# The inverse square roots of seven norms in a hybrid decoder layer: one GpSimd power each in place of ScalarE's root and VectorE's reciprocal and Newton pass

## The diff under test

The power is x to -0.5, with the exponent read from a column that holds -0.5. GpSimd does it in its own program at the step of each norm; ScalarE's roots, VectorE's reciprocals and Newton passes go. Two waits are put in place of the order that the roots gave: ScalarE waits for the sum of squares of the retention sample before it overwrites the same tile, and VectorE waits for ScalarE's copy of the first keys before its shuffle.

```diff
@@ names of the tiles @@
-    ones = sb("ones", [P, 1])
+    ones, minus_half = sb("ones", [P, 1]), sb("minus_half", [P, 1])
...
@@ the helper of VectorE @@
-    def dve_rsqrt(dve, v, y, z, root_no):
-
-        dve.wait_ge(root_ready, root_no)
-        dstep.done(nc.vector.reciprocal(y, y))
-        dstep.wait(dve)
-        dstep.done(nc.vector.tensor_tensor(z, y, y, ALU.mult))
-        dstep.wait(dve)
-        dstep.done(nc.vector.tensor_tensor(z, z, v, ALU.mult))
-        dstep.wait(dve)
-        dstep.done(nc.vector.tensor_scalar(z, z, -0.5, 1.5, ALU.mult, ALU.add))
-        dstep.wait(dve)
-        return nc.vector.tensor_tensor(y, y, z, ALU.mult)
-
     ROOTS = ["norm", "oN", "saO", "rN", "rsO", "hN", "fN"]
     ROOTS.sort(key=lambda kind: AT[kind, 0])
     root_no = lambda kind: ROOTS.index(kind) + 1
+    root_of = {"norm": (tok_var, rstd_tok, tok_ready), "oN": (head_var, head_rstd, head_ready),
+               "saO": (smp_var, smp_rstd, smp_ready), "rN": (ret_var, ret_rstd, ret_ready),
+               "rsO": (rso_var, rso_rstd, rso_ready), "hN": (var2, rstd2, last_ready), "fN": (var2, rstd2, last_ready)}
...
@@ ScalarE, first norm (the six others go alike) @@
             nc.scalar.copy(thirds(kt[:, 0, :]), wide_thirds(("ka", 0))).then_inc(kt_raw, 1)
-            act.wait_ge(var_ready, root_no("norm"))
-            nc.scalar.activation(rstd_tok[:, :], tok_var[:, :], ACT.Sqrt).then_inc(root_ready, 1)
...
@@ ScalarE, retention norm spread @@
             wide_is_full(act, key)
+            act.wait_ge(rso_summed, 1)
             nc.scalar.copy(rr[:, :, :].rearrange("p h n -> p (h n)"), wide(key)[:, 0, :]).then_inc(free_wide(key), 1)
...
@@ VectorE, first norm @@
             dve.sem_inc(var_ready, 1)
-            dve_rsqrt(dve, tok_var[:, :], rstd_tok[:, :], tok_new[:, :], root_no("norm")).then_inc(tok_ready, 1)
             dve.wait_ge(tok_ready, 1)
...
-            wide_is_full(dve, ("ka", 0))
+            dve.wait_ge(kt_raw, 1)
...
@@ VectorE, norm of the heads @@
             dve.sem_inc(var_ready, 1)
-            dve_rsqrt(dve, head_var[:, :], head_rstd[:, :], head_new[:, :], root_no("oN")).then_inc(head_ready, 1)
             dve.wait_ge(head_ready, 1)
...
@@ VectorE, the two norms of the end @@
             dve.sem_inc(var_ready, 1)
-            dve_rsqrt(dve, var2[:, :], rstd2[:, :], new2[:, :], root_no(kind)).then_inc(last_ready, 1)
...
@@ GpSimd @@
             g.memset(ones[:, :], 1.0)
+            g.memset(minus_half[:, :], -0.5)
...
+        def root(kind):
+            var, rstd_, ready = root_of[kind]
+            pool.wait_ge(var_ready, root_no(kind))
+            g.tensor_tensor(rstd_[:, :], var[:, :], minus_half[:, :].to_broadcast([P, var.shape[1]]), ALU.pow).then_inc(ready, 1)
...
+        steps.update({kind: lambda _, kind=kind: root(kind) for kind in ROOTS})
```

More of the change, by code:

```diff
@@ L311, in hybrid_layer @@
     con.update({name: table[:, TABLE_AT[name]:TABLE_AT[name] + w] for name, w in TABLE.items()})
-    ones = sb("ones", [P, 1])
+    ones, minus_half = sb("ones", [P, 1]), sb("minus_half", [P, 1])
     rstd_own = sb("rstd_own", [P, NO])
[L315 to L319, removed]
+    rstd_tok, tok_var = (sb(name, [P, NB + 1]) for name in ("rstd_tok", "tok_var"))
+    head_sum, head_rstd, head_var = (sb(name, [P, DH]) for name in ("head_sum", "head_rstd", "head_var"))
+    smp_sum, smp_rstd, smp_var = (sb(name, [P, 2]) for name in ("smp_sum", "smp_rstd", "smp_var"))
+    rso_sum, rso_rstd, rso_var = (sb(name, [P, 1]) for name in ("rso_sum", "rso_rstd", "rso_var"))
+    ret_rstd, ret_var = (sb(name, [P, RH]) for name in ("ret_rstd", "ret_var"))
     ret_scale = sb("ret_scale", [P, RH, NB])
@@ L355, in hybrid_layer @@
     set_up, spread = sem("set_up"), sem("spread")
-    var_ready, root_ready = sem("var_ready"), sem("root_ready")
+    var_ready = sem("var_ready")
     tok_ready, rstd_ready, head_ready, smp_ready, rso_ready, ret_ready, last_ready = (
@@ L1004, in out_heads @@
                                  accum_out=head_sum[:, h:h + 1]).then_inc(free_single(key), 1)
-        def head_norm(_):
-            act.wait_ge(var_ready, root_no("oN"))
-            nc.scalar.activation(head_rstd[:, :], head_var[:, :], ACT.Sqrt).then_inc(root_ready, 1)
         def turn_heads(_):
@@ L1087, in sample_out @@
             last.then_inc(os_summed, 1)
-            act.wait_ge(var_ready, root_no("saO"))
-            nc.scalar.activation(smp_rstd[:, :], smp_var[:, :], ACT.Sqrt).then_inc(root_ready, 1)
         def turn_sample_out(_):
@@ L1124, in sample_ret_out @@
                                  accum_out=rso_sum[:, :]).then_inc(rso_summed, 1)
[L1125 to L1130, removed]
         def spread_ret(_):
@@ L1140, in merge_out @@
             nc.scalar.activation(h_sq[:, f, :], h1[:, f, :], ACT.Square).then_inc(h_squared, 1)
-        def hidden_norm(_):
-            act.wait_ge(var_ready, root_no("hN"))
-            nc.scalar.activation(rstd2[:, :], var2[:, :], ACT.Sqrt).then_inc(root_ready, 1)
         def gate_sigmoid(n):
@@ L1154, in down @@
             nc.scalar.activation(h_sq[:, f, :], y_t[:, f, :], ACT.Square).then_inc(y_squared, 1)
-        def final_norm(_):
-            act.wait_ge(var_ready, root_no("fN"))
-            nc.scalar.activation(rstd2[:, :], var2[:, :], ACT.Sqrt).then_inc(root_ready, 1)
         steps = {"k01": first_keys, "norm": norm, "bc": spread_rstd, "sv": sample_values, "va": va, "S": exps, "T": turned,
-                 "O": out_heads, "oN": head_norm, "aT": turn_heads, "sc": ret_scores, "X": weighed, "sig": sigmoids,
+                 "O": out_heads, "aT": turn_heads, "sc": ret_scores, "X": weighed, "sig": sigmoids,
                  "saK": sample_keys, "saS": sample_exps, "vT": new_values, "saT": sample_turned, "saO": sample_out,
                  "saX": turn_sample_out, "rV": ret_values, "rG": ret_squares, "rK": ret_keys, "rsO": sample_ret_out,
-                 "rN": ret_norm, "rB": spread_ret, "wo": merge_out, "hN": hidden_norm, "gv": gate_sigmoid, "down": down,
-                 "fN": final_norm}
+                 "rB": spread_ret, "wo": merge_out, "gv": gate_sigmoid, "down": down}
         for at_, (kind, i) in enumerate(SCHEDULE):
@@ L1447, in sample_out @@
             dve.sem_inc(var_ready, 1)
-            dve_rsqrt(dve, smp_var[:, :], smp_rstd[:, :], smp_new[:, :], root_no("saO")).then_inc(smp_ready, 1)
             dve.wait_ge(smp_ready, 1)
@@ L1463, in ret_norm @@
             dve.sem_inc(var_ready, 1)
-            dve_rsqrt(dve, ret_var[:, :], ret_rstd[:, :], ret_new[:, :], root_no("rN")).then_inc(ret_ready, 1)
         def sample_ret_out(_):
@@ L1475, in sample_ret_out @@
             dve.sem_inc(var_ready, 1)
-            dve_rsqrt(dve, rso_var[:, :], rso_rstd[:, :], rso_new[:, :], root_no("rsO")).then_inc(rso_ready, 1)
             dve.wait_ge(rso_ready, 1)
```

## The program it belongs to

```python
def rms_norm(x, g):
    xf = x.astype(F32)
    y = xf * lax.rsqrt(jnp.mean(xf * xf, axis=-1, keepdims=True) + NORM_EPS)
    return (y * g.astype(F32)).astype(x.dtype)
...
xn = rms_norm(hp, norm_mix_g[l])                     # D_MODEL = 1024
qa, ka, va, qr, kr, vr, gr, g_a, g_b = project_in(xn, w_in[l], pos_p)
oa = diff_attn_prompt(qa, ka, va, lam)               # 8 heads, values of 128
s_p, orr = retention_prompt(qr, kr, vr, log_gamma)   # 4 heads, values of 512
hp = hp + merge_out(oa, orr, gr, g_a, g_b, ...)      # rms_plain of oa and of orr, gates, w_pa, w_pb, w_o
hp = hp + swiglu(rms_norm(hp, norm_ffn_g[l]), w_gu[l], w_down[l])
...
y_prompt = rms_norm(hp, norm_final_g)
```

## Baseline

| what | value |
|---|---|
| time before, median of 3 | 920.62 us (920.18 to 958.2) |
| span of the profiled execution, slowest core (core 1) | 941.3 us |
| cores 2 to 7 in the same execution | 914.5 to 917.7 us, granted clock 0.928 to 0.932 |
| cores 0 and 1 | 941.1 and 941.3 us, clock 0.903 and 0.898 |
| busy, core 1 | PE 805.9 us (86%), DVE 260.5 (28%), ACT 170.9 (18%), POOL 173.1 (18%) |
| chain that ended last, core 1 | PE 77%, DVE 11%, POOL 4%, issue 4%, ACT 2%, DMA 1% |

### One profiled run, no edit

The page is one execution under the profiler, slowest core; times in us unless marked ns, Lnnn a source line. Parts: engine busy times, 40 slices in busy tenths (PEclk is TensorE's granted clock), DMA queues, the critical chain, the costliest instruction groups (busy, mean ns, idle before and its releaser), DMA issues.

```text
span 941.3 us, 13323 instructions; the slowest of 8 cores (914.5 to 941.3 us)
## 1 busy us (share of the span) xinstructions
PE 805.9 (86%) x5762; PEld 766.1 (81%) x5762; DVE 260.5 (28%) x443; ACT 170.9 (18%) x310; POOL 173.1 (18%) x181
## 2 busy tenths in 40 slices
PE   5959856994599459989989997999989999999995
PEld 5949746983599359879879996998788889999995
DVE  4540433034202521344442333011214221211102
ACT  5311130113011201230201001454210002100001
POOL 5060123002310231011312105511000000122200
PEclk9978977997799778989989997999988888889998
DMA  7550400051004100661222313604976658888950
GB/s 241 203 176 32 140 26 1 2 167 45 1 1 154 59 1 1 189 201 38 97 90 69 112 52 100 220 1 131 331 235 186 188 176 263 257 240 244 286 164 24
DMA packets 39002, 121.01 MB, mean 129 GB/s; under 512 B 5280, under 2 KB 9504, under 8 KB 38688
## 3 DMA queue, kind: packets, MB, share of 16 engines
q1 hardware_dynamic: 37792, 115.96, 39.6%
q0 software_dynamic: 1152, 4.19, 1.4%
HBM read 116.11 MB, written 4.03 MB: 128 GB/s over the span
## 4 chain that ended last, share of the span: by engine, by line
PE 77%; DVE 11%; POOL 4%; issue 4%; ACT 2%; DMA 1%; DVEq 0%; SPq 0%; POOLq 0%; ACTq 0%
PE psum L480 23%; PE psum L517 20%; PE psum L623 10%; PE psum L872 8%; PE psum L698 5%; DVE s_sb L1316 2%; PE psum L674 2%; PE psum L635 2%; PE psum L654 2%; PE psum L644 2%; POOL w_l L469 2%; DVE s_sb L1300 1%; PE psum L837 1%; DVE swap L1255 1%; DMA raw<-in_w_ka 1%
## 5 line engine op out<-in xcount | busy, mean ns | idle before, releaser
L517 PE MATMUL psum<-x_hl,w_h 128*128 128x344 f32 x768 | 148.5, 330 | 44.8 <-POOL w_l L469 33.0
L517 PEld LDWEIGHTS psum<-x_hl,w_h 128*128 128x128 f32 x768 | 129.8, 196 | 45.7 <-issue 33.5
L480 PEld LDWEIGHTS psum<-x_own,raw 128*128 128x128 f32 x768 | 104.5, 212 | 21.5 <-DVE rq_raw L1343 8.8
L480 PE MATMUL psum<-x_own,raw 128*128 128x136 f32 x768 | 108.9, 304 | 13.1 <-DVE rq_raw L1343 8.2
L623 PE MATMUL psum<-w_h,x_hl 128*128 128x256 f32 x512 | 92.3, 284 | 0.0
L517 PE MATMUL psum<-x_hl,w_l 128*128 128x344 f32 x384 | 83.3, 326 | 0.0
L623 PEld LDWEIGHTS psum<-w_h,x_hl 128*128 128x128 f32 x512 | 79.6, 191 | 0.0
L623 PE MATMUL psum<-w_l,x_hl 128*128 128x256 f32 x256 | 72.3, 282 | 0.0
L469 POOL TENSOR_TENSOR w_l<-raw,w_h 128x1024 fp32r<-128x1024 f32 x19 | 45.8, 2417 | 127.3 <-ACT w_h L463 127.3
L517 PEld LDWEIGHTS psum<-x_hl,w_l 128*128 128x128 f32 x384 | 66.7, 195 | 0.0
L1605 POOL TENSOR_TENSOR swap<-swap,tables 128x1032 f32<-128x1032 f32 x8 | 20.0, 2495 | 191.5 <-DVEq L1257 165.0
(11 more groups left out here) (276 smaller groups left out, 1081.3 us busy)
## 6 DMA issues: line engine op xcount, KB each, us to landing
raw<-in_w_gu SPq DMA_DIRECT2D x26, 512.0 KB, 5.0
more<-in_w_gu SPq DMA_DIRECT2D x18, 512.0 KB, 5.3
raw<-in_w_gr SPq DMA_DIRECT2D x16, 512.0 KB, 6.9
raw<-in_w_gate SPq DMA_DIRECT2D x16, 512.0 KB, 4.8
more<-in_w_down SPq DMA_DIRECT2D x12, 512.0 KB, 5.5
raw<-in_w_vr SPq DMA_DIRECT2D x10, 512.0 KB, 10.9
raw<-in_w_down SPq DMA_DIRECT2D x10, 512.0 KB, 5.5
x_raw<-in_x_t SPq DMA_DIRECT2D x8, 516.0 KB, 11.2
```

Of the source, the lines that this page charges most:

```text
L480: last = pe.matmul(out, block_of(n, k), moving(k), start=k == 0, stop=k == KD - 1)
L517: last = pe.matmul(wide_thirds(key)[:, c, :], w[:, k, :], x_hl[:, k, part, c * C3:(c + 1) * C3], start=k == 0 and j == 0, stop=k == KD - 1 ...
```

## Measured

Slower: a run takes 4.0% more time than it did.

The changed kernel takes 957.11 and 957.99 us, against 920.18 and 920.62 us before. The ratio is 1.0404 with a 95% interval of [1.0359, 1.0448], so the kernel is slower by 4%, about 37 us. In other executions of either kernel, some cores were granted a lower clock and the time was some 20 to 40 us longer; those are left out of the comparison.

The account below looks back on a forecast made before the run. The prediction took TensorE to bound the kernel and summed 920.6 - 0.6 (last norm) - 0.8 (heads' norm) - 0.3 (four small norms) to about 919 us. Its range was 915.5 to 927 us.

Parts of the forecast that it names:

- The bound: Whole kernel: TensorE bounds it with 77% of the last-ending chain; shorter norms count only where TensorE or the end waits.
- The size of the power: GpSimd's power of 128x136: taken as 2 us, four times its 0.47 us multiply, plus 0.1 us for the semaphore.
- The last norm: End of kernel, wholly on the path: power replaces 2.75 us of root, reciprocal and Newton pass, giving back some 0.6 us.
- The norm ahead of the FFN: Ahead of the FFN: hidden while the power stays under about 3.8 us, as eight banks allow five tiles, 4.7 us.
- The norm of the heads: Heads' norm, 8 columns, delaying TensorE: power of 0.5 us replaces a chain of about 1.4 us, gaining 0.8 us.
- the five were to gain 1.1 us together: Small norms: 0.8 us from the heads' norm, 0.3 us from the four of first input, sample and retention.
- The other side: GpSimd's power as a long loop per column: 9.4 us, end 6.7 us later, TensorE stall 5.6 us, about 932 us; slower by over 2%: 0.06.

## Looking back

### Why the prediction was wrong

- **The bound.** It said that TensorE bounds the kernel and that a norm counts only where TensorE or the end of the kernel waits for it. That held. Up to the squares ahead of the FFN, with five norms moved by then, the changed kernel had lost little: its eight cores began them at 785.2 us on the mean, and the six cores of before whose clock was not lowered at 783.9. Some 35 of the 37 us came behind that point.
- **The size of the power: this step failed.** No row of the kernel before showed a power, and GpSimd's power was taken as 2 us for 128x136, four times GpSimd's multiply of 0.47 us. It takes 22.05 us, 47 times the multiply: about 0.39 us and 0.159 us for each column. The whole outcome follows from this one term. It is the main cause of the measured 37 us: with the two norms of 136 columns put back on ScalarE and VectorE, and the five small ones left on GpSimd, the kernel took 922.5 us, and in a kernel that leaves out these two roots and has a multiply of constants of the same size in the power's place, VectorE waited 0.58 us for it and TensorE, ahead of the FFN, not at all.
- **The last norm.** It was said to lie wholly on the path and to give back 0.6 us. The place was right, the sign was not: from the variance to the final scaling pass 946.18 - (923.67 + 0.30) = 22.2 us, against 909.87 - 907.12 = 2.75 before, so 19.5 us are lost. With this norm alone put back on ScalarE and VectorE the chain took 2.74 us again and the kernel 938.67 us.
- **The norm ahead of the FFN.** It was said to be hidden as long as the power stays under about 3.8 us, because the eight PSUM banks let TensorE make five more tiles; the time for them was put at 4.7 us. The mechanism held: TensorE ran on to the bank that the norm frees, and stopped. The time was mis-sized: the 96 matmuls of the trace were read as twelve tiles and are six, since each matmul of the program stands there as two. The five tiles took 9.4 us, so a power of about 8.4 us could have hidden. With 22.05 us it could not: 13.65 us of stall.
- **The clock behind the stall: left out.** The down projection begins 16.85 us later (879.78 against 862.93), 3.2 us more than the stall. In the 5.9 us behind it the granted clock is 0.50, that is 1.2 GHz, and TensorE does half the matmuls. On cores 1, 3, 5 and 7 the clock was back after about 3 us, and this cost was 1.7 us. The Trainium skill, "TensorE: Matmul & The Clock Gate", section "What's actually happening", gives 1.2 GHz for an array that has been idle and 2.4 GHz for a busy one; the trace agrees, with 0.50 behind the stall and 1.00 ahead of it.
- **The norm of the heads.** It was said to take 0.5 us of power and to gain 0.8 us. Eight columns take 1.65 us, and VectorE waits 1.82 us where the old chain took 1.38 (490.05 to 491.43 us). TensorE's wait for the copies behind it went from 4.52 to 4.96 us. In the first norm, nine columns and 1.82 us, TensorE waits 0.76 us for VectorE's copies where it waited 0.17. So two of the small norms lose 0.4 and 0.6 us, where the five were to gain 1.1 us together.
- **The other side.** The way to a slower kernel that was named was the right one, a long time per column with an exposed end and a stall ahead of the FFN; whether a loop is behind it, no run shows. Its price was too small: 9.4 us for the power and 932 us in all. A kernel that raised only 68 of the 136 columns, with a power of 11.2 us, took 935.92 us, close to that picture; the real power is twice as long.

The sum by what was measured: 16.85 us up to the down projection (13.65 stall, 3.2 clock) and 19.45 us in the last norm are 36.3 us, which is the whole difference of core 4's spans, 951.9 - 915.6. On cores 1, 3, 5 and 7 the same two terms are 34.8 us. On the mean of the cores, 953.1 against 916.2 us, the loss of 36.9 us is 1.3 us up to the squares ahead of the FFN, 16.1 in the stall and at the low clock, and 19.5 in the last norm. The 1.3 us fit the 0.4 and 0.6 us of the two small norms, but the cores of one execution differ by more than that, so how much the small norms cost in the kernel's time isn't shown to the microsecond.

That ScalarE and VectorE were relieved (35 VectorE instructions and 7 us of its busy time fewer, 8 us of ScalarE's) brought nothing that the times show: in the four norms for which TensorE or the end was seen to wait, the power took longer than the chain that it replaced. Why GpSimd's power takes so long by the column stays open. A power on VectorE, in place of GpSimd, wasn't tried.

### What to carry to other kernels

One instruction is not cheaper than six until its own cost per column is known: price it by a run of that operation on that engine, not by another operation of the same shape. A move to an idle engine is judged by latency and not by busy share where the result is awaited; here GpSimd rose from 18% to 23% busy and the kernel lost 4%. A hidden step has a budget, here the matmuls that the free PSUM banks allow: count it in time from the rows, with a group of known size to tell how many rows one tile is, and beyond it add the clock that TensorE loses to the wait itself.

### What the runs showed of the hardware

- GpSimd's float32 power costs 0.159 us a column of 128 partitions behind 0.39 us, at 1, 2, 4, 8, 9, 68 and 136 columns, while its multiply takes 0.47 us for 136 columns and 2.50 us for 1032, about 2.3 ns more a column: the power is some 70 times as long by the column. The Trainium skill, "GPSIMD Engine Reference", section "Engine selection", sends elementwise work to VectorE because GpSimd is about twice as slow with two inputs. VectorE's multiply of 128x136 takes 0.30 us against 0.47 here, so for the multiply the trace agrees in direction; the power is 22.05 us against the 2.75 us of root, reciprocal and Newton pass on ScalarE and VectorE, and no run has a power on VectorE.
- Behind a stall of TensorE of 3.08 us the granted clock was 0.50 for about 3 us, which cost 1.8 us over the stall itself. Behind one of 13.65 us it was 0.50 for about 6 us on cores 0, 2, 4 and 6 and for about 3 us on cores 1, 3, 5 and 7, which cost 3.2 and 1.7 us.
- The hand-over from VectorE to GpSimd and back took some 0.2 us beyond the instruction: 0.58 us of wait for an instruction of 0.41 us, and 22.21 us for one of 22.04.
